# Moving the loads and the turning of x behind the first two pieces of the adaptive weight

**Profiler page.** One profiled execution on the slowest core, in us unless ns is written; L12 is line 12 of the kernel. 1 busy time (PEld: TensorE's weight loads), 2 busy tenths in 40 slices (PEclk: granted clock), 3 DMA queues, 4 the chain that ended last, 5 costly groups with the idle time before them and its releaser, 6 DMA issues.

```text
span 1509.0 us, 31296 instructions
## 1 busy us (share of the span) xinstructions
PE 1429.3 (95%) x12107; PEld 1253.2 (83%) x12107; DVE 936.5 (62%) x1811; ACT 608.3 (40%) x1160; POOL 289.3 (19%) x300
## 2 busy tenths in 40 slices
PE   4999999999999899989999999989899999999996
PEld 3888899999999788865666665669799999999995
DVE  2222383599845762645666666666799943899554
ACT  4322441254423422235555555552544521454323
POOL 1000340355300200010001101000077501555000
PEclk8999999999999999999999999999899999999998
DMA  9996222332322234268999999963133223333221
GB/s 310 384 358 242 60 74 85 109 91 85 88 77 81 86 94 122 70 221 308 345 336 345 346 320 320 311 201 84 30 96 101 84 72 103 94 91 97 65 71 63
DMA packets 217583, 245.98 MB, mean 163 GB/s; under 512 B 10655, under 2 KB 154649, under 8 KB 217442
## 3 DMA queue, kind: packets, MB, share of 16 engines
q1 hardware_dynamic: 217218, 243.63, 48.6%
q10 hardware_dynamic: 224, 0.39, 0.1%
HBM read 236.91 MB, written 7.08 MB: 162 GB/s over the span
## 4 chain that ended last, share of the span: by engine, by line
PE 68%; issue 14%; DVE 9%; ACT 4%; DMA 2%; SPq 1%; POOL 1%; ACTq 0%; DVEq 0%; POOLq 0%
PE ps L1103 39%; PE ps L316 8%; PE ps L2151 4%; PE ps L2216 3%; DVE ring_lo L1095 2%; PE ps L2163 2%; PE ps L2197 2%; PE ps L1528 1%; PE ps L300 1%; DMA wada<-in_w_ada_dram 1%; PE ps L2236 1%; PE ps L2250 1%; DVE xT L340 1%; PE ps L2273 1%; DMA k_ring<-in_cache_diff_k_dram 1%
## 5 line engine op out<-in xcount | busy, mean ns | idle before, releaser
L1095 DVE TENSOR_TENSOR ring_lo<-ring_raw,ring_hi 128x512 fp32r<-128x512 f32 (+1 forms) x299 | 277.5, 961 | 49.4 <-ACT ring_hi L1081 41.1
L1081 ACT ACTIVATE ring_hi<-ring_raw 128x512 fp32r<-128x512 f32 (+1 forms) x334 | 188.5, 610 | 201.3 <-DMA ring_raw<-in_ffn_w_out_dram 177.8
L1103 PE MATMUL ps<-f2hi,ring_hi 128*128 128x288 f32 x704 | 208.7, 296 | 0.0
L1103 PE MATMUL ps<-f2lo,ring_hi 128*128 128x288 f32 x704 | 207.7, 295 | 0.0
L1103 PE MATMUL ps<-f2hi,ring_lo 128*128 128x288 f32 x704 | 207.0, 294 | 0.0
L1103 PE MATMUL ps<-hhi,ring_hi 128*128 128x288 f32 x572 | 170.0, 297 | 3.2 <-DVE tmp L1338 1.6
L1103 PE MATMUL ps<-hlo,ring_hi 128*128 128x288 f32 x572 | 168.4, 294 | 0.0
L2151 PEld LDWEIGHTS ps<-ident,k_ring 128*128 128x128 f32 x832 | 92.2, 143 | 52.6 <-issue 35.5
L1103 PEld LDWEIGHTS ps<-f2hi,ring_lo 128*128 128x128 f32 x704 | 132.6, 188 | 0.0
L1103 PEld LDWEIGHTS ps<-f2hi,ring_hi 128*128 128x128 f32 x704 | 131.9, 187 | 0.5 <-issue 0.5
L1103 PEld LDWEIGHTS ps<-f2lo,ring_hi 128*128 128x128 f32 x704 | 132.2, 188 | 0.0
(11 more groups left out here) (336 smaller groups left out, 3073.5 us busy)
## 6 DMA issues: line engine op xcount, KB each, us to landing
wada<-in_w_ada_dram SPq DMA_DIRECT2D x18, 2048.0 KB, 12.8
ring_raw<-in_ffn_w_in_dram SPq DMA_DIRECT2D x140, 256.0 KB, 3.1
k_ring<-in_cache_diff_k_dram SPq DMA_DIRECT2D x128, 256.0 KB, 4.6
v_ring<-in_cache_diff_v_dram SPq DMA_DIRECT2D x124, 256.0 KB, 4.5
ring_raw<-in_ffn_w_out_dram SPq DMA_DIRECT2D x64, 256.0 KB, 2.8
k_ring<-in_cache_win_k_dram SPq DMA_DIRECT2D x16, 768.0 KB, 5.4
v_ring<-in_cache_win_v_dram SPq DMA_DIRECT2D x16, 768.0 KB, 6.9
w<-in_w_qkv_dram SPq DMA_DIRECT2D x23, 512.0 KB, 3.7
```

Of the source, the lines that this page charges most:

```text
L1081: eng.activation(hi_of(g, i)[:, 0:n, :], raw_of(g, i)[:, 0:n, :], ACT.Copy).then_inc(sem("g_hi"), 1)
L1095: eng.tensor_tensor(lo_of(g, i)[:, 0:n, :], raw_of(g, i)[:, 0:n, :], hi_of(g, i)[:, 0:n, :].bitcast(F32), ALU.subtract).then_inc(sem("g_lo ...
L1103: m = nc.tensor.matmul(ps[:, bank, 0:TH], w, x, start=(first and n == 0), stop=(last and n == 2), skip_group_check=True)
```

**Old kernel.**

| | before |
|---|---|
| median time | 1510.45 us (1507.67 to 1511.87) |
| span of the profiled execution | 1509.0 us |
| TensorE matmul busy | 1429.3 us (95%) |
| VectorE busy | 936.5 us (62%) |
| ScalarE busy | 608.3 us (40%) |
| DMA, mean rate | 163 GB/s |

**Reference program.**

```python
def decoder_layer(x, c, mixer, ln_g, ln_b, w_ada, b_ada, f1_in, f1_out, f2_in, f2_out, w_o):
    mod = (jax.nn.silu(c) @ w_ada + b_ada).reshape(c.shape[0], N_ADA, 1, D_MODEL)
    sh1, sc1, g1, sh2, sc2, g2, sh3, sc3, g3 = [mod[:, i] for i in range(N_ADA)]
    h = x * (1.0 + sc1) + sh1
    x = layer_norm(DEEPNORM_ALPHA * x + FFN_RES * g1 * swiglu(h, f1_in, f1_out), ln_g[0], ln_b[0])
    ...
```

**Change tried.** The two loads of x are issued behind the first two pieces of `w_ada`, and the turning of x stands behind the row products and turns of these two pieces on TensorE, behind the first split of the feed-forward weight on ScalarE and VectorE. The wait for `cT` goes from the turning to the first product. No instruction is added or dropped.

```diff
@@ first_scalar
                 if half == 0:
                     split_hi(in1, 0, 0)
+                    x_scalar()
                 eng.wait_ge(sem("mods"), MODS_AHEAD * (half + 1))
@@ first_modulate
                 if half == 0:
                     split_lo(in1, 0, 0)
+                    x_vector()
                 eng.wait_ge(sem("mods"), MODS_AHEAD * (half + 1))
@@ standard_first
                 for i in range(MODS_AHEAD):
                     first_turn(i, half)
+                if half == 0:
+                    x_tensor()
                 if half == 1:
                     ada_products(MODS_AHEAD, 0)
@@ first_products
+            if n == 0:
+                pe.wait_ge(sem("cT"), 2)
             pe.wait_ge(sem(f"ada_landed{n}"), 16)
@@ start_sync
-            eng.dma_start(xtok[:], x_prompt.rearrange("b (t p) d -> p (b t) d", p=P)).then_inc(sem("x_landed"), 16)
-            eng.dma_start(xstok[:], x_sample.rearrange("b s d -> (b s) d")).then_inc(sem("x_landed"), 16)
             for half in range(2):
                 for i in range(MODS_AHEAD):
                     first_load(i, half)
                 if half == 0:
+                    eng.dma_start(xtok[:], x_prompt.rearrange("b (t p) d -> p (b t) d", p=P)).then_inc(sem("x_landed"), 16)
+                    eng.dma_start(xstok[:], x_sample.rearrange("b s d -> (b s) d")).then_inc(sem("x_landed"), 16)
                     for gu in range(2):
                         standard_load(0, gu)
@@ start_tensor
             pe.transpose(ps[:, 7, 0:121], rows[0:121, :], ident[0:121, 0:121]).then_inc(sem("rows_turned"), 1)
+
+            pe.wait_ge(sem("cols"), 1)
+
+        def x_tensor():
+            pe = nc.tensor
             pe.wait_ge(sem("x_landed"), 32)
             for k in range(DB):
                 m = pe.transpose(ps[:, 3, k * NSM:(k + 1) * NSM], xstok[:, k * P:(k + 1) * P], ident[0:NSM, 0:NSM])
             m.then_inc(sem("rows_turned"), 1)
-            pe.wait_ge(sem("cT"), 2)
             for k in range(DB):
                 if k >= 3:
                     pe.wait_ge(sem("x_copied"), k - 2)
                 for t in range(PT_):
                     m = pe.transpose(ps[:, k % 3, t * P:(t + 1) * P], xtok[:, t, k * P:(k + 1) * P], ident[:])
                 m.then_inc(sem("x_turned"), 1)
-            pe.wait_ge(sem("cols"), 1)
@@ start_scalar
+
+        def x_scalar():
+            eng = nc.scalar
             for k in range(DB):
                 eng.wait_ge(sem("x_turned"), k + 1)
                 eng.activation(xT[:, k, 0:NPR], ps[:, k % 3, :], ACT.Copy).then_inc(sem("x_copied"), 1)
@@ start_vector
-            eng.wait_ge(sem("rows_turned"), 3)
-            eng.tensor_copy(xT[:, :, NPR:T], ps[:, 3, :].rearrange("p (k s) -> p k s", s=NSM)).then_inc(sem("cols"), 1)
             eng.wait_ge(sem("lam_exp"), 1)
...
+        def x_vector():
+            eng = nc.vector
+            eng.wait_ge(sem("rows_turned"), 3)
+            eng.tensor_copy(xT[:, :, NPR:T], ps[:, 3, :].rearrange("p (k s) -> p k s", s=NSM)).then_inc(sem("cols"), 1)
             eng.wait_ge(sem("cols"), 2)
```

**Estimate beforehand.** DMA was taken to bound the first 30 us. Landing near 27.3 us, split to 28.3, and copies to 32.6 gave 2.3 us, or some 4 at lower clock, less up to 1; plus 3 us made 1513.5 us (1510.5 to 1517.0).

**Outcome.** The edit hardly moved the run time (+0.30%).

The changed kernel took 1513.87 us (median of 6 runs, 1512.04 to 1514.77), the kernel before, run beside it, 1509.46 us (6 runs, 1507.18 to 1511.87). The ratio is 1.0030, with a 95% interval of 1.0019 to 1.0040: slower by 4.4 us, or 2.9 to 6.0 us by the interval. The span of the profiled execution went from 1509.0 to 1513.0 us. Busy times hardly moved (TensorE 1430.9 us after, 1429.3 before).

A forecast was written before the change was run, and what follows sets the result against it.

The forecast's parts named there:

- Loads run back to back: In the first 30 us, DMA bounds the kernel; the last gating load lands at 25.62 us, with short work behind it.
- All of x has landed at about 25.6 us: At the start: the same bytes land by about 25.6 us as before, but now x is last.
- The split of the first weight chunk: On ScalarE ahead of the copies: chunk lands near 27.3 us, split takes 1.05 us, to 28.3 us.
- eight copies at 0.54 us: On ScalarE behind the split: eight copies of turned x at 3.78/7 = 0.54 us take 4.3 us, to 32.6 us.
- the first block starts at 32.6 us: First modulated block can start at 32.6 us, 2.3 us later than before, if TensorE turns x at full clock.
- Turning ran at full clock before: On TensorE: turning before ran at full clock, whereas behind an idle gap the granted clock was 0.54.
- the delay is some 4 us: At the first modulated block: some 4 us later if TensorE's clock comes back part of the way through the turning.
- All turning at half clock: Strongest way to a clear slowdown: turning takes 12.3 us instead of 6.1, last copy near 38.4 us, about 1518 us total.
- give back up to a microsecond: In the products behind the turning: a higher clock may give back up to a microsecond.
- Little of the shift is absorbed: Behind the start: TensorE is busy 95% of the span, so little of the later start is absorbed.
- Plus 3 us: For the whole kernel: the net slowdown taken, giving a predicted time of 1513.5 us.
- 0.66 and 0.30: For the whole kernel: chances of landing within 0.3% (0.66) and of being slower by over 0.3% (0.30).

**Why the prediction was right.**

The main cause of the 4.4 us is that the turning of x with its copies now lies between the last load that gates the start and the first modulated block: 7.65 us, where the row products, rows and turns took 4.73 us. The first block starts 3.8 us later (mean of two traces each: 33.94 against 30.12 us), and the delay reaches the end. Two runs show it. With the turning left out and the loads as changed, the kernel took 1506.80 us against 1510.13 before, and the first block started at 29.30 us; 7.7 us against the changed kernel is more than the 4.5 to 4.7 us by which the block is earlier, and the difference is not explained. With the prompt turned twice, the block started at 38.32 us and the kernel took 1518.24 us, 8.1 us over the kernel before, where the delay of the first block is 8.2 us.

- Loads run back to back, and what follows the last one that gates the start counts: this held. With x loaded and turned between the two pieces, the turning ran while the second piece was loaded, and the ratio to before was 1.0005 (0.9993 to 1.0017), although x landed 6 us later than before. The longer work alone does not count there, since part of it lies beside a load: the chain still started at the landing of x, and the first block came only 1.2 us later than before.
- All of x has landed at about 25.6 us: it was 26.33 us, 0.7 us late. The DMA engines moved only 182 GB/s from 23 to 24 us and 167 GB/s from 24 to 25 us, ahead of that landing. Before, a similar dip (215 GB/s from 12 to 14 us) stood ahead of 14.98 us, when x landed first.
- The split of the first weight chunk ends at 28.3 us, eight copies at 0.54 us follow, and the first block starts at 32.6 us: it started at 33.84 and 34.03 us, and two terms were too small by about as much. The split ended 0.5 to 0.6 us late (28.92 us in the first trace), and from there to the block it took 4.9 and 5.2 us instead of 4.3. From the third copy on the copies came 0.85 us apart until 31.92 us, because TensorE turned at a granted clock of 0.50 (1.2 GHz) behind its idle gap. The 0.54 us was the mean of seven copies in a row that leaves out the first; all eight took 4.63 us in that trace, from 17.17 to 21.80 us, and 5.15 us in the second trace of the same kernel.
- Turning ran at full clock before, and the delay is some 4 us if the clock comes back part of the way through: the first half of this is a misreading. In the kernel before the turning began at the lower pace too, behind its own idle gap (the samples took 1.11 us before and after, and 0.71 us at a granted 1.00, with TensorE kept busy ahead of their landing). The second half came out, with 1.00 (2.4 GHz) at 32.4 us and a delay of 3.8 us, but 0.7 us of it is the later landing, which the prediction did not have.
- All turning at half clock would take 12.3 us instead of 6.1, for 1518 us: this doubled a time that was already in part at the lower pace. With x between the two pieces the turning ran at 0.50 from 21 to 27 us, nearly to its end, and took 7.4 us in all, from 20.99 to 28.40 us.
- The products behind the turning may give back up to a microsecond by a higher clock: this did not show. From first block to first long run, the first pair of traces has 30.1 us after and 32.0 us before, the second 30.4 and 30.1 us. The two traces of the kernel before differ by 1.9 us here, in good part by a clock drop in the first, so that a give-back of a microsecond can be neither shown nor excluded.
- Little of the shift is absorbed behind the start: this held in the kernel that turns twice, to within the scatter of the runs.

Part of the closeness is luck. Plus 3 us was forecast, and plus 4.4 us was measured (2.9 to 6.0 us by the interval). The forecast of 1513.5 us started from a kernel before of 1510.45 us, which then took 1509.46 us, so the forecast lies only 0.4 us from the measured 1513.87 us. And the ratio of 1.0030 lies on the line between "within 0.3%" and "slower by over 0.3%", so it does not tell whether 0.66 and 0.30 were well divided.

Filling the gap alone did not shorten the start. With twenty turns of the identity matrix put into it, the first twelve turns of the prompt took 1.81 us, but then TensorE waited for ScalarE, which was at the split until 28.97 us, the clock fell to 0.50, and the first block started at 34.56 us.

On whether turning brings the clock up, the Trainium skill ("TensorE: Matmul & The Clock Gate", "Part 4: PE-mode transpose") says that the full clock does not engage for transposes in TensorE's transpose mode. The traces differ, if the turns of x, which the profile lists as MATMUL, run in that mode; no trace tells that. With the prompt turned twice TensorE did nothing but turn from 26.91 us on, and its granted clock rose from 0.50 to 1.00. The timeline and the windows of that kernel:

```profile
26.91 1.11 PE L1610 MATMUL ps<-ident,xstok 64*128 64x64 f32 x8 [3.74 <-DMA xstok<-in_x_sample_dram]
...
27.95 9.83 PE L1617 MATMUL ps<-ident,xtok 128*128 128x128 f32 x64
...
38.32 0.90 ACT L368 ACTIVATE hhi<-xT,modT 128x512 fp32r<-128x512 f32 x1
```

```profile
30.00:32.00 2.00, 2.00 (x11) 2.00 (x10) 1.32 (x2) 1.49 (x3) 0.54 (x1) 0.50 1.06 389
32.00:33.00 1.00, 1.00 (x9) 1.00 (x8) 0.00 (x0) 0.74 (x2) 0.73 (x2) 0.72 1.04 383
33.00:35.00 2.00, 2.00 (x20) 1.81 (x18) 0.00 (x0) 2.00 (x6) 0.00 (x0) 1.00 1.05 387
```

Eleven turns in 2 us become twenty; from there ScalarE's copies set the pace, six in 2 us.

**What to carry to other kernels.**

At a start that is bound by loads, the order of the loads decides which work is hidden: the load whose dependent work is shortest belongs last, and the longest dependent work (here turning and copying x) early, so that it runs while other loads are under way. Price the work that moves behind the last load at the pace that TensorE will have there, behind an idle gap, and take that pace from single instructions: the mean of a row of copies hid that the first ones were slower, and the clock column did not show it. And where a change is worth a few microseconds in 1500, trace each kernel twice before reading a give-back into one pair of traces.

**What the runs showed of the hardware that was not expected.**

The rate of the DMA engines fell near the end of the loads of x, wherever these stood: 182 GB/s from 23 to 24 us in the changed kernel, where the queue was as busy as elsewhere (share 1.05) and other stretches reach 387 GB/s. In the kernel before it was 215 GB/s from 12 to 14 us (share 1.07), and with x between the two pieces 178 GB/s from 19 to 20 us (share 1.05). The load of the samples, 0.25 MB onto 64 partitions, stands there; that it is the reason was not tested.

The granted clock fell in different places in two traces of one kernel: the stretch from 53.2 to 55 us ran at 0.50 in the first trace of the kernel before, and the same 33 products took 4.80 us instead of 5.91 us in the second.

The column of the granted clock reads 1.00 from the start of a trace to its first clock entry (18.5 us in the kernel before, 21.5 us in the changed one), whatever the pace. In the changed kernel the 64 row products at 18.38 us took 3.44 us under a column of 1.00, as long as the 3.43 us at 25.62 us in the kernel before under 0.54; with x between the two pieces they took 1.96 us at 28.33 us, at 1.00.
